# A norm's squares summed over all eight tiles on VectorE, with one set of column sums on TensorE

**Profiler page.** The page is one execution under the profiler, slowest core; times in us unless marked ns, Lnnn a source line. Parts: engine busy times, 40 slices in busy tenths (PEclk is TensorE's granted clock), DMA queues, the critical chain, the costliest instruction groups (busy, mean ns, idle before and its releaser), DMA issues.

```text
span 3571.8 us, 49388 instructions
## 1 busy us (share of the span) xinstructions
PE 3431.6 (96%) x17222; PEld 2750.1 (77%) x17222; DVE 1580.0 (44%) x2896; ACT 851.0 (24%) x1717; POOL 2121.4 (59%) x2084
## 2 busy tenths in 40 slices
PE   8999999999999999998999999999989999999998
PEld 6778788878787788886877777777868777777776
DVE  6545441116545531027654552332476545523324
ACT  2123211001232211012213531332122135313321
POOL 7645577767554577765546646445745466464455
PEclk9999999999999999999999999999999999999999
DMA  3211122222111122221212222111212122121121
GB/s 131 95 59 70 59 94 96 104 95 83 71 71 70 66 99 94 94 105 59 83 59 83 72 71 83 71 60 71 96 59 83 59 83 72 71 89 66 60 71 71
DMA packets 39904, 281.25 MB, mean 79 GB/s; under 512 B 4800, under 2 KB 5312, under 8 KB 6336
## 3 DMA queue, kind: packets, MB, share of 16 engines
q1 hardware_dynamic: 38880, 277.96, 21.5%
q10 hardware_dynamic: 864, 1.11, 0.1%
HBM read 276.96 MB, written 2.10 MB: 78 GB/s over the span
## 4 chain that ended last, share of the span: by engine, by line
PE 83%; DVE 8%; issue 3%; ACT 3%; POOL 1%; DVEq 0%; DMA 0%; ACTq 0%; POOLq 0%
PE banks L363 20%; PE banks L365 19%; PE banks L364 19%; PE banks L619 2%; PE banks L620 2%; PE banks L621 2%; PE banks L930 1%; PE banks L954 1%; PE banks L941 1%; PE banks L406 1%; PE banks L590 1%; PE banks L408 1%; PE banks L407 1%; PE banks L933 1%; PE banks L743 1%
## 5 line engine op out<-in xcount | busy, mean ns | idle before, releaser
L326 POOL TENSOR_SCALAR whi<-raw 128x512 fp32r<-128x512 f32 x1040 | 728.5, 709 | 1415.0 <-PE banks L365 1186.8
L331 POOL TENSOR_TENSOR wlo<-raw,whi 128x512 fp32r<-128x512 f32 x1040 | 1437.0, 1392 | 0.0
L363 PE MATMUL banks<-xhi,whi 128*128 128x512 f32 x2832 | 1165.9, 412 | 44.3 <-POOL wlo L331 19.9
L365 PE MATMUL banks<-xhi,wlo 128*128 128x512 f32 x2832 | 1113.6, 393 | 0.0
L364 PE MATMUL banks<-xlo,whi 128*128 128x512 f32 x2832 | 1111.0, 392 | 0.0
L363 PEld LDWEIGHTS banks<-xhi,whi 128*128 128x128 f32 x2832 | 537.3, 190 | 175.5 <-issue 45.1
L365 PEld LDWEIGHTS banks<-xhi,wlo 128*128 128x128 f32 x2832 | 535.3, 189 | 118.2
L364 PEld LDWEIGHTS banks<-xlo,whi 128*128 128x128 f32 x2832 | 537.4, 190 | 105.8 <-issue 8.2
L363 PE MATMUL banks<-yhi,whi 128*128 128x512 f32 x544 | 218.6, 402 | 17.1 <-DVE ylo L1660 5.6
L365 PE MATMUL banks<-yhi,wlo 128*128 128x512 f32 x544 | 215.0, 395 | 0.0
L364 PE MATMUL banks<-ylo,whi 128*128 128x512 f32 x544 | 214.9, 395 | 0.0
(11 more groups left out here) (286 smaller groups left out, 4617.3 us busy)
## 6 DMA issues: line engine op xcount, KB each, us to landing
raw<-weights SPq DMA_DIRECT2D x260, 1024.0 KB, 4.8
x<-x_in SPq DMA_DIRECT2D x4, 512.0 KB, 7.8
out<-merged SPq DMA_DIRECT2D x1, 2048.0 KB, 6.3
rot<-const SPq DMA_DIRECT2D x1, 512.0 KB, 11.6
rot<-const ACTq DMA_DIRECT2D x1, 512.0 KB, 3.8
wide_mask<-const ACTq DMA_DIRECT2D x1, 384.0 KB, 4.4
wide_mask<-const SPq DMA_DIRECT2D x1, 256.0 KB, 12.0
cst<-const SPq DMA_DIRECT2D x1, 232.0 KB, 9.1
```

Of the source, the lines that this page charges most:

```text
L326: pool.tensor_scalar(whi[p][:, w], raw[p][:, w], 1.0, 1.0, ALU.mult, ALU.mult).then_inc(s("hi_written"), 1)
L331: return pool.tensor_tensor(wlo[p][:, w], raw[p][:, w], whi[p][:, w].bitcast(F32), ALU.subtract)
L363: pe.matmul(dst, whi[p][:, w], hi[:, k, :], start=start and i == 0, stop=False)
L365: mm = pe.matmul(dst, wlo[p][:, w], hi[:, k, :], start=False, stop=stop and last_k)
```

**Timings so far.**

| what | before |
|---|---|
| time, median of 3 runs | 3569.55 us (3569.35 to 3570.66) |
| time of the profiled execution | 3573.59 us |
| its span in the profile | 3571.8 us |
| mean granted TensorE clock | 0.989 |
| TensorE busy (matmuls) | 3431.6 us, 96% |
| GpSimd busy | 2121.4 us, 59% |
| VectorE busy | 1580.0 us, 44% |
| ScalarE busy | 851.0 us, 24% |
| chain that ended last | TensorE 83%, VectorE 8%, ScalarE 3%, issue 3%, GpSimd 1% |

**Task.**

```python
def rmsnorm(x, g):
    xf = x.astype(jnp.float32)
    y = xf * lax.rsqrt(jnp.mean(xf * xf, axis=-1, keepdims=True) + NORM_EPS)
    return (y * g.astype(jnp.float32)).astype(x.dtype)

# first block, layer i
xn = rmsnorm(x, norm1_g[i])
proj = xn @ w_in[i]
...
x = x + merged @ w_out[i]
hn = rmsnorm(x, norm2_g[i])
gate, up = jnp.split(hn @ w_ffn_in[i], 2, axis=-1)
x = x + (jax.nn.silu(gate) * up) @ w_ffn_out[i]

# second block, each layer, and its end
h = rms_norm(x, norm_w[layer])
proj = jnp.einsum('bsd,de->bse', h, w_in[layer])
...
x = x + jnp.einsum('bsd,de->bse', merged, w_out[layer])
...
return rms_norm(x, final_norm_w)
```

**Change tried.** VectorE adds all eight tiles of squares into the first tile of the order: seven additions for each norm instead of four, each but the first behind the one before. `norm_sums` waits for the seventh and takes four columns once instead of four times. The calls between output waves go; the one call stands behind the last tile product of the first raw wave at the layers' entrances of both blocks (and `norm_spread` one tile product later than before), behind the fourth at the feed-forward's entrance, and at the end behind the last wave. In the residual stages the sixth addition (number 5) is made between the two halves of the last pair. After the feed-forward, the last pair's low parts are made ahead of its additions, and ScalarE makes its high parts ahead of its squares. The first pool projection is drained behind the first normalized tile instead of the fourth.

```diff
--- before.py
+++ after.py
@@ -418,14 +418,13 @@
                                        start=i == 0, stop=i == len(tiles) - 1)
                 return mm
 
-            def norm_sums(it, i, order):
-
-                pe.wait_ge(s("norm_added"), 4 * it + i + 1)
+            def norm_sums(it, order):
+
+                pe.wait_ge(s("norm_added"), 7 * it + 7)
                 for b in range(QB):
-                    mm = pe.matmul(psum[:, 4, b:b + 1], merged[:, order[i], b * P:(b + 1) * P], ones[:, 0:1],
-                                   start=i == 0 and b == 0, stop=i == 3, skip_group_check=True)
-                if i == 3:
-                    mm.then_inc(s("norm_sums"), 1)
+                    mm = pe.matmul(psum[:, 4, b:b + 1], merged[:, order[0], b * P:(b + 1) * P], ones[:, 0:1],
+                                   start=True, stop=True)
+                mm.then_inc(s("norm_sums"), 1)
 
             def norm_spread(it):
                 pe.wait_ge(s("norm_diag"), it + 1)
@@ -448,7 +447,7 @@
                         if (w, i) in between:
                             between[w, i]()
 
-            def output_waves(first, q, name, L, it, between=None, operand=(yhi, ylo), order=IN_ORDER, sums=3):
+            def output_waves(first, q, name, L, it, between=None, operand=(yhi, ylo)):
 
                 def ready(k):
                     if between is not None and k in (1, 4):
@@ -458,8 +457,6 @@
 
                 for i in range(4):
                     wave_t(first + i, (q + i) % 2, *operand, ready if i == 0 else None, last_first=i == 3)
-                    if 1 <= i <= sums:
-                        norm_sums(it, i - 1, order)
 
             def normed(it):
 
@@ -469,12 +466,8 @@
             with pe.Fori(0, DEPTH) as L:
                 base = L * N1
 
-                def pool_sums(i):
-                    return lambda: norm_sums(2 * L, i, DOWN_ORDER)
-
                 raw_waves(2 * L, base, 0, tiles(DOWN_ORDER),
-                          {(0, 1): pool_sums(0), (0, 3): pool_sums(1), (0, 5): pool_sums(2), (0, 6): pool_sums(3),
-                           (1, 1): lambda: norm_spread(2 * L)})
+                          {(0, 7): lambda: norm_sums(2 * L, DOWN_ORDER), (1, 2): lambda: norm_spread(2 * L)})
                 for g in range(1, 4):
                     wave_t(base + 2 * g, 0, xhi, xlo, normed(2 * L) if g == 1 else None)
                     wave_t(base + 2 * g + 1, 1, xhi, xlo)
@@ -599,7 +592,7 @@
                 outputs_read((L + 1) * HEADS1)
                 output_waves(base + W_OUT1, 1, "merged1", L, 2 * L + 1, lambda step: tail((L + 1) * HEADS1 - 1, step))
                 raw_waves(2 * L + 1, base + W_FFN, 1, tiles(IN_ORDER),
-                          {(0, 3): lambda: norm_sums(2 * L + 1, 3, IN_ORDER), (0, 6): lambda: norm_spread(2 * L + 1)})
+                          {(0, 3): lambda: norm_sums(2 * L + 1, IN_ORDER), (0, 6): lambda: norm_spread(2 * L + 1)})
                 wave_t(base + W_FFN + 2, 1, xhi, xlo, normed(2 * L + 1))
                 wave_t(base + W_FFN + 3, 0, xhi, xlo)
                 with pe.Fori(2, FT // 2) as j:
@@ -634,17 +627,10 @@
                 down(9, 0, 20)
                 down(10, 1, 0, stop=True)
 
-            for i in range(2):
-                norm_sums(2 * DEPTH, i, DOWN_ORDER)
-
             with pe.Fori(0, DEPTH) as L:
                 base = L * N2 + DEPTH * N1
-
-                def late_sums(i):
-                    return lambda: norm_sums(L + 2 * DEPTH, i, DOWN_ORDER)
-
                 raw_waves(L + 2 * DEPTH, base, 0, tiles(DOWN_ORDER),
-                          {(0, 4): late_sums(2), (0, 6): late_sums(3), (1, 1): lambda: norm_spread(L + 2 * DEPTH)})
+                          {(0, 7): lambda: norm_sums(L + 2 * DEPTH, DOWN_ORDER), (1, 2): lambda: norm_spread(L + 2 * DEPTH)})
 
                 def head_columns():
 
@@ -1001,10 +987,8 @@
                     half_wave(4 * GROUPS, half, False)(0, KT)
                 pe.wait_ge(s("fox_read"), (L + 1) * GROUPS + 1)
                 projection(base + W_PC, 2)
-                output_waves(base + W_OUT2, 0, "merged2", L, L + 2 * DEPTH + 1, operand=(m2hi, m2lo),
-                             order=DOWN_ORDER, sums=2)
-            for i in (2, 3):
-                norm_sums(3 * DEPTH, i, DOWN_ORDER)
+                output_waves(base + W_OUT2, 0, "merged2", L, L + 2 * DEPTH + 1, operand=(m2hi, m2lo))
+            norm_sums(3 * DEPTH, DOWN_ORDER)
             norm_spread(3 * DEPTH)
 
 
@@ -1035,11 +1019,9 @@
                         act.wait_ge(s_x[i // 2], 32 + 16 * (i < 2))
                     else:
                         act.wait_ge(s("x_pair"), 4 * it + i - 3)
-                    for f in range(2) if i < 3 else ():
+                    for f in range(2):
                         z_high(it, t + f)
                     act.activation(merged[:, t:t + 2, :], x[:, t:t + 2, :], ACT.Square).then_inc(s("norm_squared"), 1)
-                    for f in range(2) if i == 3 else ():
-                        z_high(it, t + f)
 
             def spread_out(it):
 
@@ -1484,11 +1466,19 @@
                                                  ALU.mult, ALU.mult))
                 own.done()
 
+            def accumulate(it, j, order):
+
+                first, t = order[0], tiles(order)[j + 1]
+                if j:
+                    dve.wait_ge(s("norm_added"), 7 * it + j)
+                dve.tensor_tensor(merged[:, first, :], merged[:, first, :], merged[:, t, :], ALU.add)\
+                   .then_inc(s("norm_added"), 1)
+
             def add_squares(it, i, order):
 
                 dve.wait_ge(s("norm_squared"), 4 * it + i + 1)
-                dve.tensor_tensor(merged[:, order[i], :], merged[:, order[i], :], merged[:, order[i] + 1, :], ALU.add)\
-                   .then_inc(s("norm_added"), 1)
+                for j in (2 * i - 1, 2 * i) if i else (0,):
+                    accumulate(it, j, order)
 
 
             for first in drained:
@@ -1522,7 +1512,7 @@
                     dve.nop().then_inc(s("raw_scaled"), 1)
                     dve.nop().then_inc(drained[1], 2)
 
-                raw_norm(2 * L, {3: first_pool})
+                raw_norm(2 * L, {0: first_pool})
 
                 own.begin()
                 first_gate()
@@ -1668,16 +1658,21 @@
                             dve.wait_ge(s("last_first"), output + 1)
                             dve.tensor_tensor(x[:, t, :], x[:, t, :], bank(2 * p), ALU.add).then_inc(s("x_last"), 1)
                             z_low(it, 2 * i, t)
+                            dve.wait_ge(s("last_squared"), output + 1)
+                            accumulate(it, 5, order)
                         dve.wait_ge(wave_done, first + i + 1)
                         if i == 3:
                             dve.tensor_tensor(x[:, t + 1, :], x[:, t + 1, :], bank(2 * p + 1), ALU.add).then_inc(s("x_pair"), 1)
-                            dve.wait_ge(s("last_squared"), output + 1)
                         else:
                             dve.tensor_tensor(x[:, t:t + 2, :], x[:, t:t + 2, :], bank(2 * p, 2), ALU.add)\
                                .then_inc(s("x_pair"), 1)
                         dve.wait_ge(s("x_pair"), 4 * it + i - 3)
                         dve.nop().then_inc(drained[p], 2)
-                        add_squares(it, i, order)
+                        if i < 3:
+                            add_squares(it, i, order)
+                        else:
+                            dve.wait_ge(s("norm_squared"), 4 * it + 4)
+                            accumulate(it, 6, order)
                         for f in range(2) if i < 3 else (1,):
                             z_low(it, 2 * i + f, t + f)
 
@@ -1741,9 +1736,9 @@
                         dve.wait_ge(s("x_pair"), 4 * it - 1)
                         dve.nop().then_inc(drained[0], 10)
                         dve.nop().then_inc(drained[1], 12)
+                z_pair(3)
                 add_squares(it, 2, DOWN_ORDER)
                 add_squares(it, 3, DOWN_ORDER)
-                z_pair(3)
                 dve.nop().then_inc(s("x_out"), 1)
 
 
```

**Forecast.** TensorE was taken to bound the kernel nearly everywhere. Of 18.9 us for 21 sums, 5.4 + 1.8 + 1.6 + 0 + 1.3 + 0.4 = 10.5 us would count, giving 3559.0 us, between 3554.5 and 3565.0.

**Outcome.** Run time stayed within half a per cent, down by 0.45%.

| what | before | after |
|---|---|---|
| median of 6 runs of each | 3570.11 us (3567.62 to 3577.41) | 3556.29 us (3551.18 to 3559.90) |
| ratio, 95% interval | | 0.9955 (0.9945 to 0.9965) |
| time of the profiled execution | 3573.59 us | 3551.30 us |
| its span | 3571.8 us | 3549.5 us |
| mean granted TensorE clock in it | 0.989 | 0.992 |

The change makes the kernel 0.45% faster: 16.1 us of 3569.55 by the ratio, with 12.5 to 19.6 us in the interval.

What follows compares the result with a forecast made beforehand.

Steps and rivals of the forecast that it cites:

- feed-forward entrances: Norms 2 and 4: all three removed sums stood in the stream and the last addition has slack; 2.7 us each, 5.4.
- 7, end: At the kernel's end, two of the removed sums stood in TensorE's stream: 1.8 us gained.
- The price of a set: One sum of four columns holds TensorE 0.80 us and slows the next product from 0.39 to 0.49: about 0.9 us.
- The additions ahead of the bank release: Second layer's start: additions ahead of the release TensorE awaits cost 1.1 of 2.7 us, leaving 1.6.
- The start of the kernel: Kernel's start: the last additions end after the first wave and the one sum waits; 0.4 us gained.
- The second block's entrances: First: sums partly filled a wait, release later, normalization awaited, 0 us; second: same chain leaves 1.3 of 2.7.
- The strongest counter-case: All 21 new additions take 1.75 us in the chain: 36.8 against 18.9 us saved, 3587 us; slower by over 0.2%: 0.05.
- the delayed release: Second layer's start: new additions stand ahead of the banks' release, for which TensorE already waits 3.1 us; 1.1 us lost.
- the waiting sum at the start: Kernel's start: the one sum left waits for additions ending after the first wave; only 0.4 us gained.

**Why the direction was right and the gain was forecast too small.**

The main cause of the measured outcome is TensorE's time in the column sums. Where TensorE bounds the stage, a set of four one-column matmuls holds it 0.80 us and costs the next product another 0.10 us. 21 sets are gone, 18.9 us at that price, of which about 15 were won at equal granted clock. With 21 such sets, on constant operands, put back beside all of the new additions and moves the kernel took 1.0005 (0.9995 to 1.0015) of the time before. With three of four sets merely left out of the kernel before it took 0.9947 (0.9928 to 0.9966) of it, and the changed kernel takes 0.9955 (0.9945 to 0.9965). By that ratio the changed kernel stands at 3553.5 us, 1.0 us below the low end of the forecast's range of 3554.5 to 3565.0.

The forecast had this cause and its price right, and failed in what it took off: 8.4 us of the 18.9, for additions of VectorE that would delay TensorE and for sums that had only filled a wait. The traces take off 4.2. Three of the deductions were given without a working: 1.1 us for an addition that took 0.80 in the trace of before, 1.4 at the second block's second entrance, and 2.3 at the kernel's start. Per norm, read at landmarks of TensorE (the same instruction in both traces), with 0.2 us taken off for each product at half pace, one that starts 0.43 us ahead of the next instead of 0.23 (us):

| norm, and where its sums stood | forecast | in the traces | landmarks before, after |
|---|---|---|---|
| 1, start of the kernel | 0.4 | 1.4 | 14.46 to 144.69, 13.97 to 143.44 |
| 2 and 4, feed-forward entrances | 2.7 each | 3.0 and 2.8 | 385.81 to 449.57, 383.92 to 441.67; 1173.34 to 1235.49, 1163.42 to 1222.76 |
| 3, second layer's start | 1.6 | 2.5 | 449.57 to 914.13, 441.67 to 903.72 |
| 5, second block's first entrance | 0 | 0.9 | 1235.49 to 1642.45, 1222.76 to 1626.17 |
| 6, second block's second entrance | 1.3 | 2.2 | 2451.37 to 2782.27, 2435.09 to 2761.74 |
| 7, end | 1.8 | 1.9 | 3449.93 to 3557.59, 3429.47 to 3535.27 |
| sum | 10.5 | 14.7 | |

How a row is made: between the landmarks of the first row the kernel after takes 0.76 us less, and its trace has 0.60 us more of half pace there, so the work takes 1.36 us less. The first row begins with TensorE's first product:

```profile
14.46 0.79 PE L363 MATMUL banks<-xhi,whi 128*128 128x512 f32 x1 [14.46 <-POOL wlo L331]
```

```profile
13.97 0.79 PE L363 MATMUL banks<-xhi,whi 128*128 128x512 f32 x1 [13.97 <-POOL wlo L331]
```

It came 0.49 us earlier in the trace of the kernel after. That is scatter and not the change: with 21 sets put back into the changed kernel it came at 13.88, and with no additions in it at 14.44. The stretches between the rows differ by up to 0.6 us either way and add 0.1, which makes up the 15.3 us between the two profiled executions without the clock. The rows of norms 5 and 6 are the least firm, as over 2 us of half pace are taken off in each: in the execution with two of the additions moved behind the signal that frees TensorE's banks, norm 5 has 2.6 by the same count.

- **The price of a set, 0.9 us, was right.** At the feed-forward entrances, where all three sets stood in an unbroken stream and the additions had slack, the forecast said 2.7 us each, and the traces show 3.0 and 2.8. At the end it said 1.8, and they show 1.9.
- **The additions ahead of the bank release (norm 3, 1.6 us) failed.** At the second layer's start TensorE waits 3.1 us for VectorE's signal that the feed-forward's banks are free. The forecast took VectorE's operations ahead of this release as a queue in which one more addition delays it by 1.1 us. The release isn't behind them in time. In the changed kernel, in order of start, from the timelines of VectorE, ScalarE and TensorE:

```profile
793.42 2.47 DVE L1474 TENSOR_TENSOR merged<-merged 128x512 f32<-128x512 f32 x2
793.64 1.33 ACT L1004 ACTIVATE xhi<-x,gains 128x512 fp32r<-128x512 f32 x2 [1.25 <-DVE x L1729]
795.38 0.49 PE L363 MATMUL banks<-xhi,whi 128*128 128x512 f32 x1 [3.12 <-DVEq L1737]
```

  TensorE starts at 795.38, while the two additions run until 795.89. It starts 0.41 us after ScalarE's second high part, which ends at 794.97. In the kernel before the same two are 0.41 us apart:

```profile
801.54 1.33 ACT L1020 ACTIVATE xhi<-x,gains 128x512 fp32r<-128x512 f32 x2 [1.25 <-DVE x L1734]
...
803.28 0.73 PE L363 MATMUL banks<-xhi,whi 128*128 128x512 f32 x1 [3.12 <-DVEq L1742]
```

  The signal is sent by VectorE's queue, which stops for that high part. The wait is 3.12 us in both kernels, and with these two additions put behind the release it stayed at 3.1 at both entrances. The Trainium skill says in "Perfetto Trace Analysis", section "DVE / Act Engine Instruction", that an instruction is pushed into a wait queue and that the sequencer is then ready for the next one; by that rule a signal can leave ahead of an operation that stands before it in the program, and the trace agrees, by 0.51 us here.
- **The start of the kernel (norm 1, 0.4 us) failed.** The forecast said that the last additions would end after the first wave and that the one sum left would wait for them, which would take 2.3 us of the 2.7. From the timelines of VectorE and TensorE of the changed kernel:

```profile
25.42 0.50 PE L363 MATMUL banks<-xhi,whi 128*128 128x512 f32 x1 [0.90 <-DVE xlo L1433]
26.98 1.41 DVE L1474 TENSOR_TENSOR merged<-merged 128x512 f32<-128x512 f32 x2
28.61 0.95 PE L425 MATMUL banks<-cst,merged 128*128 128x1 f32 x8
```

  The last two additions took 1.41 us together and ended at 28.39, ahead of the sum at 28.61, which waited for nothing. TensorE waited instead for low parts that the earlier additions had pushed back, 0.90 us at 25.42 and a little at the next tile. These waits cost some 1.3 us, and 1.4 of the 2.7 us stayed. With all additions left out of the changed kernel the row shows 2.7.
- **The second block's entrances were partly right.** The forecast said that sums in a wait are worth nothing and that VectorE's normalization takes the rest. The 1.23 us that it took for the part of the wait that a sum filled is TensorE's idle time ahead of that sum; the two sums and this idle time together stood in the wait for the banks' release. At norm 5, when TensorE spreads the norm's factor over the partitions, the kernel has gained 0.2 us, and at that point of norm 6 1.2 (1.3 forecast). TensorE's wait for the normalized tiles even grew, from 5.4 to 6.8 us. The release of the banks did not come later, as the forecast had said: at the first entrance VectorE's signal stands at 1589.0 before and 1576.3 after, 3.3 us behind TensorE's last product in both. The further 0.7 and 1.0 us appear behind the spread. At the second entrance TensorE waits 1.84 us instead of 3.12 for VectorE's convolution; what shortened it, and what the 0.7 us at the first one are, the runs don't settle.
- **The strongest counter-case, additions of 1.75 us in the chain everywhere, did not come.** The 49 additions took 999 ns in the mean. Leaving all of them out of the changed kernel made it no faster at equal clock, as far as two runs each resolve it (3560.5 against 3559.0 us at 0.989): the 1.3 us at the start and the 0.5 at the end that came free were lost again in other waits. Most of the additions lie in VectorE's waits for ScalarE's squares: VectorE stands idle 34.1 us ahead of its 49 additions, and stood idle 33.3 ahead of the 28.

So the low end of the range was too high because the deductions were too large, 8.4 us where 4.2 were right. Near half of that error is two steps that the traces refute, the delayed release and the waiting sum at the start (1.9 us together); most of the rest came behind the second block's entrances, and its cause stays open. The difference of the profiled executions, 22.3 us, would have misled the other way, as 7.0 us of it are products at half pace, which either kernel has more or fewer of from execution to execution.

**What to carry to other kernels.**

Where TensorE bounds a stage, small matmuls of one column are not small: four of them held it here for 0.9 us, as long as four products of 512 columns at 0.23 us each. Adding their operands first on an engine that waits anyway was worth most of TensorE's time in them (15 of 18.9 us), save where they lay in a wait or where the additions held up something else that TensorE needs, as at the start of this kernel. Before a new operation is charged to a release that stands behind it in program order, look in the timeline for what the release really follows. Compare executions at equal granted clock: here 0.003 of it was as much as half to two thirds of the change.

**What the runs showed of the hardware.**

TensorE's half-pace stretches are not tied to the program's waits alone. Behind the same wait of 2.81 us in front of the output waves eight products ran at half pace in the profiled execution before and none in the one after. Behind the wait of 3.12 us the changed kernel ran seven products at half pace in the second layer and none at the second block's entrance. The Trainium skill says in "TensorE: Matmul & The Clock Gate", Part 1, that the gate on TensorE's clock takes only two values with TensorE's activity, 1.2 and 2.4 GHz; the trace agrees: starts of products lie 0.43 or 0.23 us apart. Over a whole execution 0.001 of mean granted clock went with about 3 us (3.2 in the kernel before, 2.6 in the changed one).
